# The second layer's first weight blocks loaded and rounded during the last heads of the first layer's attention

## The edit

SyncE's program in the attention starts four blocks in place of two, the latter two once head 13 is weighed. ScalarE and VectorE split block 0 ahead of the last head's iteration, and block 1 behind it, ahead of the last head's output. For this the stream's tiles and semaphores are made outside the second layer's program block, and the order of the attention's value buffers in memory is altered. The second layer begins its rounding with block 2 and its loads with block 4.

```diff
--- before.py
+++ after.py
@@ -979,7 +979,8 @@
             sb = lambda n, s, d=F32: ctx.enter_context(nc.sbuf_tensor(f"la_{n}", s, d))
             t = self.tensors = {}
             t["k_rows"] = [sb(f"k_rows{m}", [P, NT, NOPE]) for m in range(2)]
-            t["v_hi"], t["v_lo"] = ([sb(f"{n}{m}", [P, NT, VDIM], F32R) for m in range(3)] for n in ("v_hi", "v_lo"))
+            v = {(n, m): sb(f"{n}{m}", [P, NT, VDIM], F32R) for m in (1, 0, 2) for n in ("v_hi", "v_lo")}
+            t["v_hi"], t["v_lo"] = ([v[n, m] for m in range(3)] for n in ("v_hi", "v_lo"))
             t["kn_hi"], t["kn_lo"] = ([sb(f"{n}{m}", [P, TOK], F32R) for m in range(2)] for n in ("kn_hi", "kn_lo"))
             t["k_squares"] = sb("k_squares", [P, 2, NOPE])
             t["r_k"] = [sb(f"r_k{m}", [P, NT]) for m in range(2)]
@@ -1051,6 +1052,9 @@
                 ws.load(sp, h)
             for n in range(2):
                 sp.wait_ge(t_full, use["k", HEADS - 2 + n, 1] + 1)
+                following.ws.start_load(sp, n)
+            sp.wait_ge(summed, HEADS - 2)
+            for n in range(2, following.ws.early):
                 following.ws.start_load(sp, n)
 
         def gpsimd(pool):
@@ -1231,7 +1235,14 @@
             def round_weights(k, ahead):
                 ws.round(act, k + ahead)
 
+            def round_following(n):
+                for q in range(2):
+                    act.wait_ge(scored[q], HEADS)
+                following.ws.round(act, n)
+
             for i, (a, n, k) in enumerate(iterations):
+                if a == HEADS - 1:
+                    round_following(0)
                 before = iterations[i - 1][0] if i else None
                 own, early = scored_in(a)
                 parts = [(round_output, before, 0), (round_keys, n, 0), (exp, own, 0), (round_weights, k, 1), (round_keys, n, 1),
@@ -1242,6 +1253,7 @@
                 for do, h, m in parts:
                     if h is not None:
                         do(h, m)
+            round_following(1)
             round_output(HEADS - 1, 0)
 
         def vector(dve):
@@ -1300,6 +1312,8 @@
                 ws.rest(dve, k + ahead)
 
             for i, (a, n, k) in enumerate(iterations):
+                if a == HEADS - 1:
+                    following.ws.rest(dve, 0)
                 before = iterations[i - 1][0] if i else None
                 own, early = scored_in(a)
                 parts = [(take_output, before, 0), (rest_output, before, 0), (find_max, own, 0), (rest_keys, n, 0),
@@ -1310,6 +1324,7 @@
                 for do, h, m in parts:
                     if h is not None:
                         do(h, m)
+            following.ws.rest(dve, 1)
             take_output(HEADS - 1, 0)
             rest_output(HEADS - 1, 0)
 
@@ -1331,14 +1346,18 @@
         self.slabs += [("out", i) for i in range(SUB)]
         self.plan = [(s, kind, i, b * PER_BLOCK) for s, (kind, i) in enumerate(self.slabs) for b in range(self.BLOCKS)]
         blocks = [block(io["second_blocks"], n, PER_BLOCK) for n in range(len(self.plan))]
-        self.ws = WeightStream(nc, "second_w", keep["long_ring"], blocks, 10, early=2, hi_depth=6)
+        self.ws = WeightStream(nc, "second_w", keep["long_ring"], blocks, 10, early=4, hi_depth=6)
+        self.rounded = 2
+        self.ws.hi_made, self.ws.lo_made, self.ws.used = (nc.alloc_semaphore(f"second_w_{n}") for n in ("hi_made", "lo_made", "used"))
+        self.ws.lo, self.ws.hi = keep["long_ring_lo"], keep["long_ring_hi"]
 
     def build(self, nc):
         io, keep, slabs, plan, ws, BLOCKS = self.io, self.keep, self.slabs, self.plan, self.ws, self.BLOCKS
         with ExitStack() as ctx:
             sb = lambda n, s, d=F32: ctx.enter_context(nc.sbuf_tensor(f"sl_{n}", s, d))
             sem = lambda n: nc.alloc_semaphore(f"sl_{n}")
-            ws.place(sb, sem)
+            sb("second_w_lo", [P, ws.depth, PER_BLOCK * BANK], F32R)
+            sb("second_w_hi", [P, ws.hi_depth, PER_BLOCK * BANK], F32R)
             ident, o_both, o_hi, o_lo = (keep[n] for n in ("ident", "qn", "qn_hi", "qn_lo"))
             end_of = lambda s: (s + 1) * BLOCKS
             KV_SLAB, Q_SLAB, OUT_SLAB = SUB, SUB + 1, SUB + 1 + 2 * SWKV
@@ -1714,7 +1733,7 @@
                         act.wait_ge(summed, u - 1)
                     nc.scalar.activation(flat(pt_hi[u % 2][:, :, :]), banks[:, PROBS[u % 2], :], ACT.Copy).then_inc(p_hi, 1)
 
-                for n in range(AHEAD):
+                for n in range(self.rounded, AHEAD):
                     ws.round(act, n)
                 act.wait_ge(consts_loaded, 16 * CONSTS)
                 for n, (s, kind, i, k) in enumerate(plan):
@@ -1920,6 +1939,9 @@
             kept(place, keep, "left", ("x_place", [P, 2 * KD * LIVE], F32))
             with nc.sbuf_tensor("long_ring", [P, 10, PER_BLOCK * BANK], F32, side="left") as keep["long_ring"]:
                 pass
+            with nc.sbuf_tensor("long_ring_lo", [P, 10, PER_BLOCK * BANK], F32R, side="left") as keep["long_ring_lo"]:
+                with nc.sbuf_tensor("long_ring_hi", [P, 6, PER_BLOCK * BANK], F32R, side="left") as keep["long_ring_hi"]:
+                    pass
             kept(place, keep, "left", ("ring", [P, 7, PER_BLOCK * BANK], F32))
             stages = [stage(nc, io, keep) for stage in (KeyLatents, Queries, LatentAttention, SecondLayer)]
             latents, queries, attention, second = stages
```

## The computation

```python
D_MODEL, SEQ = 2048, 1024
def mla_layer(x, ...):                      # first layer: latent attention, 16 heads
    h = rmsnorm(x, norm_g)
    c_q, c_kv, k_r, gate = jnp.split(h @ w_in, ...)
    q = (rmsnorm(c_q, q_norm_g) @ w_uq).reshape(B, S, MLA_HEADS, MLA_NOPE + MLA_ROPE)
    kv = (rmsnorm(c_kv, kv_norm_g) @ w_ukv).reshape(B, S, MLA_HEADS, MLA_NOPE + MLA_V)
    ...
    o = chunk_causal_attention(q_cat, k_cat, v, (MLA_NOPE + MLA_ROPE) ** -0.5)
    o = o.reshape(B, S, MLA_WIDTH) * jax.nn.silu(gate)
    return x + o @ w_o

def shared_kv(x, kv_norm_g, w_kv, k_norm_g):  # between the layers
    kv = (rmsnorm(x, kv_norm_g) @ w_kv).reshape(B, S, 2, SW_KV_HEADS, SW_HEAD_DIM)
    ...

def swa_layer(x, ...):                      # second layer: sliding window, 32 heads
    q, gate = jnp.split(rmsnorm(x, norm_g) @ w_in, [SW_WIDTH], axis=-1)
    ...
    return x + (o * jax.nn.silu(gate)) @ w_o
```

## The kernel as it stood

| | us |
|---|---|
| median of 3 runs (lowest to highest) | 972.21 (970.32 to 972.62) |
| the profiled execution's own time | 961.92 |
| its span, slowest core (core 2); the cores | 960.1; 949.2 to 960.1 |
| PE busy in the span | 871.3 (91%) |
| DVE busy | 604.1 (63%) |
| ACT busy | 533.9 (56%) |
| second layer, from the entry of its block to the end, core 2 | 658.2 to 960.1 |

### Its profile

One profiled execution on the slowest core, in us unless ns is written; L12 is line 12 of the kernel. 1 busy time (PEld: TensorE's weight loads), 2 busy tenths in 40 slices (PEclk: granted clock), 3 DMA queues, 4 the chain that ended last, 5 costly groups with the idle time before them and its releaser, 6 DMA issues. The chain is left out here.

```text
span 960.1 us, 14484 instructions; the slowest of 8 cores (949.2 to 960.1 us)
## 1 busy us (share of the span) xinstructions
PE 871.3 (91%) x5610; PEld 793.8 (83%) x5610; DVE 604.1 (63%) x897; ACT 533.9 (56%) x1106; POOL 241.1 (25%) x349
## 2 busy tenths in 40 slices
PE   4989959989798999999999999986999988889887
PEld 4989959878788989999999999966999866767665
DVE  3444259667585355555555555453887569999976
ACT  4665455654453565555555555542654468676854
POOL 0001031175956522333332234210111120000000
PEclk9999979998998999999999999997999989999999
DMA  8884156664551100000010000004777588797876
GB/s 225 243 266 172 45 187 194 178 188 130 161 170 50 45 23 23 23 23 23 23 44 24 23 23 24 23 23 141 265 292 236 164 265 272 240 287 267 259 218 229
DMA packets 41619, 137.07 MB, mean 143 GB/s; under 512 B 7888, under 2 KB 8336, under 8 KB 39760
## 3 DMA queue, kind: packets, MB, share of 16 engines
q1 hardware_dynamic: 41552, 136.16, 44.5%
HBM read 135.09 MB, written 1.05 MB: 142 GB/s over the span
## 5 line engine op out<-in xcount | busy, mean ns | idle before, releaser
L132 DVE TENSOR_TENSOR sl_second_w_lo<-long_ring,sl_second_w_hi 128x1024 fp32r<-128x1024 f32 x136 | 166.9, 1244 | 49.9 <-ACT sl_second_w_hi L125 49.2
L125 ACT ACTIVATE sl_second_w_hi<-long_ring 128x1024 fp32r<-128x1024 f32 x136 | 138.8, 1053 | 43.4 <-DMA long_ring<-in_second_blocks 28.3
L144 PE MATMUL la_kv<-kv_w_hi,c_hi 128*128 128x256 f32 x512 | 149.2, 291 | 0.0
L146 PE MATMUL la_kv<-kv_w_hi,c_lo 128*128 128x256 f32 x512 | 144.6, 282 | 0.0
L145 PE MATMUL la_kv<-kv_w_lo,c_hi 128*128 128x256 f32 x512 | 144.6, 282 | 0.0
L154 PE MATMUL q_banks<-q_x_both,q_query_w_hi 128*128 128x384 f32 x320 | 101.7, 385 | 13.7 <-DVE q_query_w_lo L132 7.3
L145 PEld LDWEIGHTS la_kv<-kv_w_lo,c_hi 128*128 128x128 f32 x512 | 97.7, 191 | 0.0
L146 PEld LDWEIGHTS la_kv<-kv_w_hi,c_lo 128*128 128x128 f32 x512 | 97.7, 191 | 0.0
L144 PEld LDWEIGHTS la_kv<-kv_w_hi,c_hi 128*128 128x128 f32 x512 | 97.5, 190 | 0.1
L144 PE MATMUL kl_banks<-kl_latent_w_hi,kl_x_hi 128*128 128x288 f32 x256 | 78.5, 307 | 13.2 <-DVE kl_latent_w_lo L442 12.2
L154 PE MATMUL sl_banks<-qn,sl_second_w_hi 128*128 128x384 f32 x256 | 78.2, 377 | 8.1 <-DVE sl_second_w_lo L132 8.1
(11 more groups left out here) (254 smaller groups left out, 2212.2 us busy)
## 6 DMA issues: line engine op xcount, KB each, us to landing
long_ring<-in_second_blocks SPq DMA_DIRECT2D x136, 512.0 KB, 5.5
ring<-in_gate_blocks SPq DMA_DIRECT2D x40, 512.0 KB, 4.7
ring<-in_x_rows SPq DMA_DIRECT2D x8, 1024.0 KB, 4.9
kv_w_raw<-in_ukv_blocks SPq DMA_DIRECT2D x16, 512.0 KB, 3.6
x_place<-in_x_tiles SPq DMA_DIRECT2D x6, 1024.0 KB, 6.7
ring<-in_uq_blocks SPq DMA_DIRECT2D x16, 384.0 KB, 3.1
kl_raw<-in_latent_blocks SPq DMA_DIRECT2D x8, 576.0 KB, 12.6
x_place<-in_x_tiles SPq DMA_DIRECT2D x8, 256.0 KB, 11.9
```

What stands on the lines that cost most here:

```text
L125: self.nc.scalar.activation(hi, raw, ACT.Copy).then_inc(self.hi_made, 1)
L132: self.nc.vector.tensor_tensor(lo, raw, hi.bitcast(F32), ALU.subtract).then_inc(self.lo_made, 1)
L144: nc.tensor.matmul(to, a_hi, b_hi, start=clear, stop=False, skip_group_check=True)
L146: return nc.tensor.matmul(to, a_lo, b_hi, start=False, stop=last, skip_group_check=True)
```

## Forecast, written ahead of the run

The start of the second layer was taken to bound the kernel, TensorE idling until blocks are loaded and split. Block 4 starting 3 to 5.5 us earlier, less up to 2 us for the clock, gave 3.6 us: 968.6 us, range 965.8 to 971.4.

## Measured

New time over old: 0.9956, so close to no change.

The changed kernel takes 966.93 us (median of 6 runs, 965.98 to 968.13) against 971.27 us of the kernel before in the same set of runs (6 runs, 969.55 to 974.13). The ratio is 0.9956, 95% interval 0.9935 to 0.9977: faster by 4.3 us, and clear of no change.

What follows compares the result with a forecast made beforehand.

Steps and rivals of the forecast that it cites:

- its sum: Start of the second layer: 3.6 us saved in all, the gain from earlier splitting included, for 968.6 us.
- The split at the entry: Second layer's entry: with blocks 0 and 1 split in the attention, the 2.37 us before the first matmul goes.
- 0.9 us of delay ahead of the last output: End of the attention: VectorE's share of block 1 ends at 655.96, where the output's copy began at 655.10.
- the net 1.5 us: Second layer's entry: splitting's saving less VectorE's delay, bringing the first matmul near 659.1.
- The wait for block 4: Second layer, four blocks in the ring: TensorE next waits for block 4, which starts 3 to 5.5 us earlier than before.
- The deduction of up to 2 us for the clock: At block 4's start: up to 2 us off the gain if TensorE's idling again drops the clock.
- The strongest case against: Block 4 lands no earlier than 672.5 as eight cores fetch at once, later waits swallow the rest: 971.5 us.
- That time won early is passed on: Second layer, 675 to 700 us: TensorE is busy throughout, so time won before then should be passed on.

## Afterwards

### Why the prediction was right in its sum, and the step in it that missed

**The main cause.** The change gains because TensorE's first shortage of blocks comes later and is shorter. (The entry is the moment at which the engines enter the second layer's program block; a slab is 8 weight blocks; a block is rounded by ScalarE as the first half of its split.) Before, two blocks were loaded when the second layer began; on core 2 block 3 was issued 4.4 us after the entry and rounded 12 us after it, and the four cores of each profile that entered last waited 2.0 to 4.4 us for it. With two more blocks loaded during the attention, and none split there, no core waited over 0.3 us, and the kernel took 0.9962 of the time of the kernel before (0.9931 to 0.9993). With only the splitting moved it took 0.9999 (0.9963 to 1.0035). The whole change measured 0.9956 (0.9935 to 0.9977) in the first set of runs, 4.3 us, and 0.9986 (0.9958 to 1.0015) in a second, which alone does not show a gain; the mean over the executions of the second set without the lower clock is 960.3 us against 963.0. The prediction had said 3.6 us less than 972.21 us (the median of three runs), so 968.6 us, and 966.93 us was measured, 4.3 us less than 971.27 (six runs). That the two differences lie so close is partly luck, as the second set gives 2.7 us.

**The split at the entry: the saving sized rightly, but not worth its price here.** Splitting blocks 0 and 1 during the attention was to save 2.37 us at the entry against 0.9 us of delay ahead of the last output. Measured were 2.35 us (the first matmul 0.04 us after the entry in place of 2.39) and 0.6 us (3.77 us from the last output matmul to the entry in place of 3.15). The step that missed is that the prediction called the net 1.5 us a gain of its own, though in its own sum TensorE then stands waiting for block 4, and a wait that ends with a landing swallows what was saved ahead of it. On the cores that enter last TensorE mostly reached the next block that was not there sooner: with the split alone, two blocks loaded as before, the latest core waited 2.21 us for block 2 and 3.85 us for block 3. The four late cores took their first slab 27.4 us after the entry on average, against 28.1 and 28.8 in two profiles of the kernel before, and the 0.6 us of delay come on top.

**The wait for block 4: right.** With four blocks in the ring TensorE was to run out 11.4 us after the entry, and block 4 to start 11.9 to 14.3 us after it, because its transfer is issued behind the inputs and constants. Measured on the cores that waited in the first profile: the blocks ended 10.9 to 12.5 us after the entry, block 4 started 12.8 to 14.4 us after it. Before, it started 18.3 us after the entry (core 2, 676.48, where the prediction had estimated 676.6). The deduction of up to 2 us for the clock was needed too, and was 1.7: core 4 of the changed kernel, having waited for block 4, was granted 0.50 from 674.0 to 677.2, and its four blocks from there to the taking of the first slab took 11.2 us, where the same four took 9.5 us on core 2 before. So 5.4 us earlier at block 4 became 3.7 us at the first slab, 3.1 us with the delay. That the order of issue costs is shown by moving it: with blocks 4 and 5 ahead of the constants and inputs the whole change took 0.9926 (0.9909 to 0.9943) on another chip than the 0.9986, and six of eight cores waited 0.2 us at most; the loads alone with the same order took 0.9949 (0.9935 to 0.9964). Only there the early split shows, about 3 us sooner after the entry at the fourth slab on most cores (74.7 to 75.2 against 77.7 to 78.1), less the 0.6 us of delay. The two intervals overlap slightly, so the 0.0023 between the ratios is probable, not shown. The strongest case against, that block 4 lands no earlier than 13.4 us after the entry because all cores fetch at once, did not come true: it was rounded 10.4 to 12.0 us after it.

**That time won early is passed on: right at the full clock.** In the second set, at a granted clock of 0.97 to 1.00 between 680 and 740 us, the cores that had waited were 4.7 us earlier at the fourth slab (78.7 against 83.4 us after the entry, means of four), 4.1 us with the delay. In the first profile of the changed kernel they were not, since TensorE was granted 0.85 to 0.88 of its clock on one die for 60 us and a slab took 20.2 us in place of 18.2. The change does not by itself bring that clock: the same kernel had 1.00 there in another execution, and the kernel before had means of 0.94 to 0.95 on two cores in five executions of the second set, at 970.5 to 976.0 us. That it made the clock no likelier in the first set is not shown. How far the clock entered the timed runs of the kernel before there can't be told, as their clocks are not known; they took 971.27 us where its profiled execution, at the full clock in this stretch, took 961.92. So the 4.3 us of the measurement are no more exact than their interval.

**The clock in the rows.** After 5.53 us without work, TensorE of core 2 of the kernel before was granted 0.50, the lower of the two levels of its clock (1.2 and 2.4 GHz), from 660.60 to 665.00, and its 384-column matmuls took 0.57 us (the very first 0.69); from 667 on, having multiplied throughout, it was granted 1.00 and they took 0.36 us. The Trainium skill, TensorE: Matmul & The Clock Gate, Part 1, has the same two states, half rate after idleness and full rate after activity. The same section names a peak-current limit that puts a whole die at 13/16 of the clock under dense matmuls; the level of 0.81 in the rows agrees with it. The rows differ on its reach: in one execution of the changed kernel cores 0 and 1 had a mean of 0.82 over the first 200 us while cores 2 and 3 of the same die had 0.97 and 0.95.

### What to carry to other kernels

At a boundary between stages, list when each of the first blocks is issued, landed, split and wanted, and move the item that is last: to start the multiplying sooner mostly lengthens the next wait while a later block is the one that is missing. Issue the transfers that are wanted first ahead of small constants, and let no engine wait for constants in front of work that does not use them. Judge such a change by marks counted from the boundary on several cores and executions, since a clock that is granted differently can undo 4 us in one profile.

### What the runs showed of the hardware that was not expected

- The granted clock has a third level beside 0.50 and 1.00, a steady 0.81, in stretches with TensorE busy throughout. It came and went between executions of one kernel, on cores in pairs (0 and 1, or 2 and 3) or on all cores of a die, for up to 159 us of one execution; a slab at it and the full clock mixed took 20.2 us in place of 18.2.
- Five constants of 0.5 to 8 KB took SyncE 3.1 us to issue at the entry (core 2 of the kernel before, 659.52 to 662.59), and landed 3.9 to 5.0 us after their issue on core 4 of the changed kernel. A block of 512 KB, 64 times the largest of them, took 5.4 us over that core's whole kernel (median) and 8.1 us between 655 and 690 us.
